# The output projection as Strassen steps of seven block products

**Profiler page.** How to read it: one execution, slowest core, us unless ns; L and a number is a source line. 1 busy time by engine, 2 the same in 40 slices (tenths; PEclk the granted TensorE clock), 3 DMA queues, 4 the chain that set the end, 5 groups by cost and what they waited for, 6 DMA issues and landing times. The chain is left out here.

```text
span 2991.4 us, 57130 instructions
## 1 busy us (share of the span) xinstructions
PE 2873.3 (96%) x21635; PEld 2694.5 (90%) x21635; DVE 1896.2 (63%) x2928; ACT 1077.3 (36%) x1830; POOL 1050.5 (35%) x1057
## 2 busy tenths in 40 slices
PE   5979999999999999999999999899999999999998
PEld 4849999999999999999999999788867988988986
DVE  4587787777776767776777532476545544654755
ACT  5233223322222242323344433574423323333333
POOL 3164665643333354544444443332243020010000
PEclk8999999999999999999999999999999999999999
DMA  9944444544444377777888766674299683673772
GB/s 346 355 161 138 155 148 166 170 152 154 152 154 137 116 240 181 182 183 165 215 234 241 182 175 174 223 201 131 68 290 292 188 288 123 210 263 121 224 239 92
DMA packets 442427, 570.53 MB, mean 191 GB/s; under 512 B 36548, under 2 KB 343428, under 8 KB 439172
## 3 DMA queue, kind: packets, MB, share of 16 engines
q1 hardware_dynamic: 411174, 458.40, 48.9%
q0 software_dynamic: 23888, 84.58, 12.6%
q10 hardware_dynamic: 7200, 25.53, 2.3%
HBM read 418.98 MB, written 151.53 MB: 191 GB/s over the span
## 5 line engine op out<-in xcount | busy, mean ns | idle before, releaser
L3110 PE MATMUL banks<-h_hi,wc_lo 128*128 128x272 f32 x4256 | 1227.9, 289 | 0.0
L3110 PEld LDWEIGHTS banks<-h_hi,wc_lo 128*128 128x128 f32 x4256 | 801.8, 188 | 0.0
L3108 PE MATMUL banks<-h_hi 128*128 128x272 f32 x2432 | 703.9, 289 | 13.8 <-DVE col L2910 10.7
L3109 PE MATMUL banks<-h_lo,h_hi 128*128 128x272 f32 x2432 | 702.0, 289 | 0.0
L3108 PE MATMUL banks<-h_hi,wc_hi 128*128 128x272 f32 x1824 | 526.4, 289 | 0.9 <-DVE mod_t L2981 0.7
L3109 PE MATMUL banks<-h_lo,wc_hi 128*128 128x272 f32 x1824 | 526.3, 289 | 0.0
L3108 PEld LDWEIGHTS banks<-h_hi 128*128 128x128 f32 x2432 | 459.5, 189 | 16.3 <-DVE wc_lo L2893 9.3
L3109 PEld LDWEIGHTS banks<-h_lo,h_hi 128*128 128x128 f32 x2432 | 460.8, 189 | 0.0
L2746 ACT COPY col<-banks 128x544 f32<-128x544 f32 x304 | 186.7, 614 | 654.0 <-PE banks L3110 627.3
L2893 DVE TENSOR_TENSOR wc_lo<-xn_t,h_hi 128x512 fp32r<-128x512 f32 x228 | 187.2, 848 | 271.0 <-ACT h_hi L2723 270.6
L3108 PEld LDWEIGHTS banks<-h_hi,wc_hi 128*128 128x128 f32 x1824 | 343.3, 188 | 4.6 <-issue 4.1
(11 more groups left out here) (336 smaller groups left out, 5268.0 us busy)
## 6 DMA issues: line engine op xcount, KB each, us to landing
raw<-in_w_in SPq DMA_DIRECT2D x76, 1024.0 KB, 6.7
u_raw<-in_w_out SPq DMA_DIRECT2D x96, 512.0 KB, 5.1
scratch_proj<-col SPq DMA_DIRECT2D x78, 544.0 KB, 3.3
ada_w<-in_w_ada SPq DMA_DIRECT2D x16, 2048.0 KB, 14.4
u_raw<-in_w_pb SPq DMA_DIRECT2D x48, 512.0 KB, 4.9
col<-scratch_proj POOLq DMA_DIRECT2D x44, 544.0 KB, 6.5
scratch_proj<-col ACTq DMA_DIRECT2D x42, 544.0 KB, 3.3
scratch_proj<-col POOLq DMA_DIRECT2D x32, 544.0 KB, 5.7
```

The lines of the kernel that those rows point to most:

```text
L3108: nc.tensor.matmul(dst, hi[:, j, :], high, start=(fresh and j == 0), stop=False, skip_group_check=True)
L3109: nc.tensor.matmul(dst, hi[:, j, :], low, start=False, stop=False, skip_group_check=True)
L3110: mm = nc.tensor.matmul(dst, lo[:, j, :], high, start=False, stop=(j == KB - 1), skip_group_check=True)
```

**Old kernel.**

| what | us |
|---|---|
| median of 3 runs (2989.05 to 2994.06) | 2992.27 |
| the profiled execution's span | 2991.4 |
| TensorE busy, of 100 us from 2500, from 2600, from 2700 | 100.00, 100.00, 100.00 |
| GpSimd busy in the same three stretches | 1.65, 14.29, 0.00 |
| VectorE busy in the same three stretches | 63.17, 50.53, 51.90 |
| ScalarE busy in the same three stretches | 36.79, 30.52, 33.98 |
| TensorE's waits from 2340 us to the end, all together | 4.2 |

**Reference program.**

```
u_a = (o_a * silu(z_a)) @ w_pa          # 512 rows of w_pa
u_b = (o_b * silu(z_b)) @ w_pb          # 1024 rows of w_pb
m   = sigmoid(g_a) * u_a + sigmoid(g_b) * u_b
x   = x + gate * (m @ w_out)            # 2048 x 2048
y   = x * rsqrt(mean(x*x) + eps) * g_final
```

**Change tried.** The merge runs over two chunks of tokens (384, and 640 + 64 samples, the second multiplied in two pieces by the same split weights). Its rows `m` are no longer kept and split in SBUF but stored to scratch memory. The output projection becomes eight units: two halves of the prompt tokens (512), two halves of the contraction (1024), two halves of the columns (1024). In each unit the blocks are 256 tokens x 512 x 512 and seven products stand for eight. Four of the left operands are sums of blocks of `m`, which GpSimd makes: it loads rows from scratch, makes four sums, stores them, and they are loaded again as operands. Four of the right operands are sums of blocks of `w_out`, made by GpSimd in SBUF. Results gather in PSUM and, across products, in `y_half`. Sample tokens are multiplied in the plain way beside four of the seven products. ScalarE and VectorE empty PSUM; gate and residual go to GpSimd and to adding DMAs; the tail differs.

```diff
-        COLS = ((0, 3 * P), (3 * P, 6 * P), (6 * P, TOK))
+        COLS = ((0, 3 * P), (3 * P, TOK))
+        PIECES = (((0, 3 * P),), ((0, 3 * P), (3 * P, 5 * P + SMP)))
...
+        LEFT = ("S1", "A11", "A12", "S2", "S3", "S4", "A22")
+        FRESH = (True, True, True, False, False, False, False)
+        BANK_OF = (0, 2, 4, 2, 2, 0, 2)
...
+        SUM_TURN = ((0, 0), (1, 0), (0, 1), (1, 1))
...
+            def load_sums(x):
+                q, h = SUM_TURN[x // 4]
+                if x % 4 == 0:
+                    last = KT + HALF_K * (h + 1)
+                    merged_before(pool, last - 2)
+                    merged_before(pool, last - 1)
+                need(pool, sums_stored, 16 * x, SUMS_STORED0)
+                for y in range(2):
+                    pool.dma_start(sums[:, y].rearrange("p t n -> p (t n)"),
+                                   m_rows[HALF_K * h + 4 * y + x % 4][:, 2 * PAIR * q:2 * PAIR * (q + 1)]).then_inc(sums_landed, 16)
+
+            def take_sums(x):
+                q, h = SUM_TURN[x // 4]
+                a11, a21, a12, a22 = (sums[:, k, t] for k in range(2) for t in range(2))
+                pool.wait_ge(sums_landed, SUMS_LANDED0 + 32 * (x + 1))
+                for y, (out, one, two, op) in enumerate(((a11, a11, a21, ALU.subtract), (a21, a21, a22, ALU.add),
+                                                         (a22, a22, a11, ALU.subtract), (a12, a12, a22, ALU.subtract))):
+                    need(pool, sums_set, 4 * x + y, SUMS_SET0)
+                    nc.gpsimd.tensor_tensor(out, one, two, op).then_inc(sums_set, 1)
+                pool.wait_ge(sums_set, SUMS_SET0 + 4 * x + 4)
+                j = x % 4
+                pool.dma_start(sum_rows[q, h][:, :, j * PAIR:(j + 1) * PAIR].rearrange("b p n -> p b n"),
+                               sums[:].rearrange("p k t n -> p (k t) n")).then_inc(sums_stored, 16)
+
+            def weight_sum(s, x):
+                if x == 0:
+                    w_landed_for(pool, s, "11")
+                    w_landed_for(pool, s, "12")
+                    nc.gpsimd.tensor_tensor(w12[:], w12[:], w11[:], ALU.subtract).then_inc(w_sum, 1)
+                if x == 1:
+                    w_landed_for(pool, s, "22")
+                    pool.wait_ge(u_lo_set, U_LO_SET0 + STEP_N + 7 * s + 1)
+                    nc.gpsimd.tensor_tensor(w12[:], w22[:], w12[:], ALU.subtract).then_inc(w_sum, 1)
...
+            for n in range(STEP_N):
+                store_merged(n)
...
+                if n >= 24:
+                    load_sums(n - 24)
+                if n == 29:
+                    weight_sum(0, 0)
+                if n >= 24:
+                    take_sums(n - 24)
+            x = STEP_N - 24
+            for s in range(UNITS):
+                q, h, g = of_unit(s)
+                for place in range(4):
+                    if x < 16:
+                        load_sums(x)
+                    if place < 3:
+                        weight_sum(s, place + 1)
+                    elif s < UNITS - 1:
+                        weight_sum(s + 1, 0)
+                    if x < 16:
+                        take_sums(x)
+                        x += 1
+                    if place == 0 and s > 1 and of_unit(s - 1)[1]:
+                        gated(s - 1, "21", "a6")
+                        add_x(s - 1)
...
+        def w_source(s, n):
+
+            return (w12, w11, w21, w12, w11, w22, w21)[n]
+
+        def w_high(act, w):
+            s, n = w // 7, w % 7
+            if n in (0, 3, 4, 6):
+                act.wait_ge(w_sum, W_SUM0 + 4 * s + {0: 1, 3: 2, 4: 3, 6: 4}[n])
+            else:
+                w_landed_for(act, s, {1: "11", 2: "21", 5: "22"}[n])
...
+                act.wait_ge(p2_done, P2_DONE0 + w - 1)
+            nc.scalar.copy(wide(u_hi[w % 2]), w_source(s, n)[:]).then_inc(u_hi_set, 1)
...
+        def pe_output(pe):
+            for s in range(UNITS):
+                q, h, g = of_unit(s)
+                for n in range(7):
+                    par = (7 * s + n) % 2
+                    hi, lo = wide(u_hi[par]), wide(u_lo[par])
+                    pe.wait_ge(u_lo_set, U_LO_SET0 + STEP_N + 7 * s + n + 1)
+                    if g == 0:
+                        pe.wait_ge(left_lo_set, LEFT_LO0 + left_no(s // 2, n))
+                    if q and n in (0, 1, 2, 5):
...
+                            nc.tensor.matmul(dst, both, hi[:, j, :], start=(n < 2 and j == 0), stop=False, skip_group_check=True)
+                            mm = nc.tensor.matmul(dst, both, lo[:, j, :], start=False, stop=(j == 3), skip_group_check=True)
...
+                    for i in range(2):
...
+                        dst = banks[:, BANK_OF[n] + i, :]
+                        for j in range(4):
+                            high = left_hi[n][:, j, i * P:(i + 1) * P]
+                            low = left_lo[n][:, j, i * P:(i + 1) * P]
+                            nc.tensor.matmul(dst, high, hi[:, j, :], start=(FRESH[n] and j == 0), stop=False, skip_group_check=True)
+                            nc.tensor.matmul(dst, low, hi[:, j, :], start=False, stop=False, skip_group_check=True)
+                            mm = nc.tensor.matmul(dst, high, lo[:, j, :], start=False, stop=(j == 3), skip_group_check=True)
+                        mm.then_inc(first_done if i == 0 else p2_done, 1)
```

More of the change, by code:

```diff
@@ L1768, in decode_step @@
[L1768 to L1774, removed]
+        CW = WN[0]
+        STEP_N = NCH * KT
@@ new lines, in decode_step, with group, of_k @@
+        o_lo1 = [at(f"o_lo1{g}", [P, 4, WN[1]], F32R, A0 + lo) for g, (hi, lo) in enumerate(LATER_AT)]
+        o_raw1 = [at(f"o_raw1{g}", [P, 4, WN[1]], F32, A0 + lo) for g, (hi, lo) in enumerate(LATER_AT)]
+        def group(first, later, ch, g):
+            return later[g][:] if ch else first[:, 4 * g:4 * g + 4, :]
+        def of_k(first, later, ch, k, a, b):
+            return later[k // 4][:, k % 4, a:b] if ch else first[:, k, a:b]
+        gate_nat = [at(f"gate_nat{x}", [9, D // 2], F32, A0 + off) for x, off in enumerate((131584, 184832))]
@@ L1816, in decode_step @@
[L1816 to L1834, removed]
+        y_stored, Y_STORED0 = (work_landed, x_raw_landed[6]), (16 * len(PICKS), 16)
@@ new lines, in decode_step, with emptied, merged_before @@
+        event_of = {(s, name): (eng, sum(e == eng for _, _, e in EVENTS[:x + 1])) for x, (s, name, eng) in enumerate(EVENTS)}
+        def emptied(eng, s, name):
+            if (s, name) in event_of:
+                by, n = event_of[s, name]
+                eng.wait_ge(by_act if by == "act" else by_vec, (BY_ACT0 if by == "act" else BY_VEC0) + n)
+        steps_done = lambda n: n + 1 if n < KT else 2 * n - KT + 2
+        def merged_before(eng, n):
+            eng.wait_ge(m_stored[n % 2], M_STORED0[n % 2] + 16 * (n // 2 + 1))
@@ new lines, in load_oz, with w_block @@
+            for g in range(3):
+                first = T_ZB + 4 * (g - 1) if g else T_ZA
+                sp.dma_start(o_raw1[g][:, :, 0:np_], scr["att"][4 * g:4 * g + 4, :, a:SEQ].rearrange("m p n -> p m n"))\
+                    .then_inc(oz_landed, 16)
+                sp.dma_start(z_raw1[g][:], scr["proj"][first:first + 4, :, a:b].rearrange("m p n -> p m n"))\
+                    .then_inc(oz_landed, 16)
+        def w_block(h, g, name):
+            k0 = h * HALF_K * P + (name[0] == "2") * 4 * P
+            c0 = g * (D // 2) + (name[1] == "2") * NW
+            return w_out[k0:k0 + 4 * P, c0:c0 + NW].rearrange("(k p) n -> p k n", p=P)
@@ L1863, in sp_merge @@
             sp.wait_ge(prep_set, 6 * NB)
[L1864 to L1877, removed]
-                    for x in range(2):
[L1879 to L1919, removed]
-                    if unit == 3 and ch == OUT:
-                        sp.wait_ge(prod_done, PROD_DONE0 + 2 * KT * ch + KT)
-                        for x in range(2):
-                            for b in range(NB):
-                                r0 = x * SMP + b * NT
-                                sp.dma_start(gate_s[r0:r0 + NT, :], scr["resid"][b:b + 1, :].to_broadcast([NT, D]))\
-                                    .then_inc(gate_moved, 16)
@@ new lines, in sp_merge @@
+            for n in (STEP_N - 2, STEP_N - 1):
+                load_gates(n)
+            merged_before(sp, KT + HALF_K - 2)
+            merged_before(sp, KT + HALF_K - 1)
+            for n in (1, 2, 0):
+                load_left(sp, 0, n)
+            sp.wait_ge(prod_done, PROD_DONE0 + steps_done(STEP_N - 1))
+            load_w(sp, 0, "21")
+            for n in range(3, 7):
+                load_left(sp, 0, n)
+            sp.dma_start(g_row[:], ins["g_final"].rearrange("(o n) -> o n", o=1).to_broadcast([P, D])).then_inc(small_in, 16)
@@ new lines, in sp_merge @@
+            for s in range(UNITS):
+                next_left(s, 0)
+                next_left(s, 1)
+                next_left(s, 2)
+                next_w(s, "12", 3)
+                next_w(s, "11", 4)
+                if s == 1:
```

(267 more changed lines are left out.)

798 lines of the change are left out of this document (426 added, 372 removed).

**Estimate beforehand.** The prediction took TensorE to bound the stage, with added GpSimd work that TensorE waits for. It summed 2992 - 44 + 73 + 5 = about 3026 us, took 3020 us as shorter rounds were possible, range 2965 to 3045.

**After the run.** The edit cost 4.1% of the run time.

| kernel | median us | to the kernel before (95% interval) |
|---|---|---|
| before | 2990.84 | |
| after | 3114.76 (3109.21 to 3117.99, 4 runs) | 1.041 (1.0396 to 1.0425) |

What follows compares the result with a forecast made beforehand.

Steps and rivals of the forecast that it cites:

- 192 matmuls less, 44 us: Output projection: 512-column matmuls on TensorE fall from 1664 to 1472, at 0.227 us each 44 us less.
- Rounds through one buffer put GpSimd behind, and unit 2 starts 65 to 85 us late: Projection, units 0 and 1: 15.5 us rounds, some 14 without weight sum; unit 2's weight sum ready near 160 us, not 76.
- Later units run at TensorE's pace, with splits of about 4.5 us against products of 5.45 us: Projection after the delay: operand splits fit within each product's time, so the sum has no added time here.
- The tail costs perhaps 5 us more: End of the kernel, after the projection: perhaps 5 us added to the sum.
- The merge keeps its matmuls, and so its time: Merge, before the projection: matmuls unchanged, fewer weight splits lie off the path; no term in the sum.
- the first two steps: Projection: 44 us less for fewer matmuls, and 73 us more in the sum for the delay by GpSimd's rounds.

**Why the prediction missed.**

It said slower and was right in that, but gave 3020 us (2965 to 3045) for a kernel that takes 3114.8 us.

**The main cause** is GpSimd's new work, in two ways: it comes late, and while it runs VectorE cannot make the low parts of the operands, for which TensorE waits. That work is the rounds of block sums (load rows of `m`, make four sums, store them) and the weight sums (sums of blocks of `w_out`). With the rounds, all but 8 of 2048 columns of the weight sums and all but 8 columns of the tail's multiplications by g_final left out, the kernel took 2984.2 us and the projection 353.2 us instead of 473.2. The rounds alone left out gave 3046.4 us, the weight sums alone cut to 8 columns 3064.0 us.

- *192 matmuls less, 44 us.* Held where TensorE runs undisturbed: the count is 1472, and twelve matmuls in such a product still take 2.72 us. With GpSimd's new work left out as above the projection ran in 353.2 us, 31 us below the 384.2 us of before and 19 us above the matmuls alone.
- *Rounds through one buffer put GpSimd behind, and unit 2 starts 65 to 85 us late.* The mechanism held: a round took 14.6 us, the first one of unit 0 began 34.6 us after the projection did, and the first weight sum for unit 2 was ready 153 us after it, near the 160 us forecast. Unit 2 started 157.4 us after unit 0 instead of 76.3 us, 81 us late. That this lies in the forecast range is in part luck: with the rounds left out units 0 and 1 still took 95.8 us, so the rounds account for 62 us, and most of the other 20 us went only when the weight sums were cut to 8 columns as well (78.3 us), a cost that the next step put at nothing.
- *Later units run at TensorE's pace, with splits of about 4.5 us against products of 5.45 us.* This step failed, and is the largest part of the miss: units 2 to 7 took 315.8 us instead of 257.9. The split was costed with each engine's own durations, and the sum had no term for one engine holding up the other. But a low part of 2.28 us, which reads two operands from SBUF, waits until a running GpSimd operation has ended (then up to 6.0 us, 3.1 us on the mean of all), and GpSimd then waits for VectorE. With the weight sums cut to 8 columns these units took 277.2 us. With rounds and real weight sums both left out, long operations on GpSimd that no engine waits for brought 21.8 us back in units 1 to 7, half of the 43.0 us that real weight sums cost there, with 108.0 us of GpSimd time. VectorE's low parts there grew by 28 us with these operations and by 48 us with the real sums, for which ScalarE waited 6.0 us; so most of the other half goes with VectorE's blocked operations too, but no run shows that by itself.
- *The tail costs perhaps 5 us more.* Mis-sized: 33.5 instead of 12.1 us, 21 us more. A gate multiplication and an addition on VectorE took 10.14 and 5.79 us, each ending 1.1 us after a multiplication on GpSimd; with the rounds left out and the weight sums and these multiplications cut to 8 columns they took 1.2 and 1.3 us and the tail 20.1 us. What makes the other 8 us was not looked into.
- *The merge keeps its matmuls, and so its time.* Missed by 19 us: the second chunk's token loads went ahead of a step's weights in the same queue, and ScalarE waited up to 15.1 us for them. Only the trace shows this; no run took it out.

What the sum got from the first two steps (44 less, 73 more, against 44 and 81) was nearly right; the terms of 0, 5 and 0 us for later units, tail and merge were 58, 21 and 19 us. Against these, 11 us were saved that the sum did not have: the merge began 4.6 us earlier, and the projection before had taken 6.5 us more than its 1664 matmuls at 0.227 us.

**What to carry to other kernels.**

Before work is moved to an idle GpSimd, add its time to that of VectorE's operations with two SBUF operands in the same stretch: here the two ran one after the other, so that sum has to fit, not each of them alone. As an estimate from their free durations, the seven low parts (2.28 us) and four weight sums (4.6 us) of a unit already filled 34 of the 38 us of a unit without samples, before any gate or left operand. Making each weight sum in four pieces did not help here (3044.9 against 3046.4 us); it moved the wait to the other engine. And where one queue makes both what is wanted next and what is wanted two units later, count its rounds up to the last one that the next unit waits for.

**What was not expected of the hardware.**

GpSimd and VectorE exclude each other to the hundredth of a microsecond: all 31 low parts of 2048 columns that began under a GpSimd operation ended 2.15 or 2.16 us after it, against 2.28 us when free. The blocked engine does not always get the next turn: VectorE's operation of 10.14 us in the tail waited through three multiplications, and with the rounds left out one low part took 8.33 us, through two weight sums. Four operations of 512 columns took 4 x 1.95 = 7.8 us against VectorE's work where one of 2048 columns took 5.3 us on the mean (162.8 us for 31).

```profile
3057.46 4.94 DVE u_lo L2403
3062.40 0.61 DVE y_half L2472
3063.15 0.77 PE banks L2731
3063.91 0.43 PE banks L2732
3064.34 0.43 PE banks L2733
```

Counted over the projection, 128 starts lie 0.35 to 0.6 us apart, 127 of them where the granted clock was 0.50, and cost 27 us of the 139 us beyond the matmuls; with the rounds left out and the weight sums cut to 8 columns it was 24 starts and 5 us.
